# Modulation weights of layer 0 loaded as f32 halves, the second block of x loaded behind them, and a new order of the work

**Profiler page.** How to read it: one execution, slowest core, us unless ns; L and a number is a source line. 1 busy time by engine, 2 the same in 40 slices (tenths; PEclk the granted TensorE clock), 3 DMA queues, 4 the chain that set the end, 5 groups by cost and what they waited for, 6 DMA issues and landing times.

```text
span 682.1 us, 14136 instructions; the slowest of 8 cores (676.4 to 682.1 us)
## 1 busy us (share of the span) xinstructions
PE 601.9 (88%) x4528; PEld 357.4 (52%) x4528; DVE 444.6 (65%) x777; ACT 475.1 (70%) x839; POOL 246.2 (36%) x302
## 2 busy tenths in 40 slices
PE   0029999989999999999997699999999999998895
PEld 0026566647665765544543456665656656455442
DVE  0304667679889888976785842655647566566876
ACT  2608998989999987764652814767667685667685
POOL 6000318537375655325410003042331423404374
PEclk9999999999999999997998799999999999998998
DMA  8999508740653323527789394221517226235544
GB/s 233 192 169 227 101 1 127 114 94 15 126 104 86 56 63 52 100 48 201 211 252 228 111 151 78 56 48 55 113 36 147 47 55 109 57 100 166 190 168 180
DMA packets 41796, 79.56 MB, mean 117 GB/s; under 512 B 3534, under 2 KB 28778, under 8 KB 38908
## 3 DMA queue, kind: packets, MB, share of 16 engines
q0 software_dynamic: 7408, 40.16, 32.7%
q1 hardware_dynamic: 34316, 38.50, 18.1%
HBM read 90.47 MB, written 22.04 MB: 165 GB/s over the span
## 4 chain that ended last, share of the span: by engine, by line
PE 71%; DMA 10%; DVE 8%; issue 5%; ACT 5%; POOL 1%; DVEq 0%; ACTq 0%; SPq 0%; POOLq 0%
PE P L622 20%; DMA mem<-ada_w 6%; PE P L799 6%; PE S L622 5%; PE O L622 4%; PE P L753 4%; DMA mem<-x 3%; PE Y L622 2%; PE Y L753 2%; PE O L638 2%; PE X L622 2%; PE O L893 2%; PE X L753 2%; PE Y L859 2%; PE S L871 2%
## 5 line engine op out<-in xcount | busy, mean ns | idle before, releaser
L622 PE MATMUL P<-hT,mem 128*128 128x512 bf16 x688 | 162.2, 383 | 3.4 <-ACT mem L1209 2.0
L622 PEld LDWEIGHTS P<-hT,mem 128*128 128x128 bf16 x688 | 66.1, 99 | 77.9 <-issue 10.0
L1910 POOL TENSOR_TENSOR mem<-mem 128x512 bf16<-128x512 f32 x24 | 27.7, 1156 | 138.6 <-ACT mem L1248 132.2
L1807 POOL TENSOR_TENSOR xe<-mem,zero 128x8 f32<-128x8 f32 x36 | 11.8, 334 | 110.0 <-DVE mem L1468 109.7
L1630 DVE TENSOR_TENSOR mem<-P,mem 128x512 bf16<-128x512 f32 x32 | 21.9, 683 | 40.9 <-PE P L622 40.9
L1468 DVE TENSOR_TENSOR_SCAN mem<-consts_sb,mem 128x516 f32<-128x516 f32 x36 | 46.0, 1276 | 3.7
L799 PE MATMUL P<-mem,hT 128*128 128x256 bf16 x384 | 45.3, 273 | 0.2 <-DVE mem L1633 0.2
L799 PEld LDWEIGHTS P<-mem,hT 128*128 128x128 bf16 x384 | 37.5, 98 | 5.3 <-issue 0.5
L1880 POOL TENSOR_TENSOR ogT<-ogT,mem 128x512 bf16<-128x512 bf16 x24 | 30.6, 1282 | 26.4 <-ACT mem L1159 26.2
L1652 DVE TENSOR_TENSOR mem<-S,mem 128x512 bf16<-128x512 f32 x48 | 32.7, 684 | 11.3 <-PE S L871 11.2
L1005 ACT ACTIVATE mem<-mem 128x1024 bf16<-128x1024 f32 x17 | 17.9, 1054 | 30.7 <-DVE mem L1562 29.0
(11 more groups left out here) (394 smaller groups left out, 1531.4 us busy)
## 6 DMA issues: line engine op xcount, KB each, us to landing
mem<-ada_w POOLq DMA_DIRECT2D x12, 1024.0 KB, 13.0
y<-mem SPq DMA_DIRECT2D x14, 512.0 KB, 6.2
mem<-x POOLq DMA_DIRECT2D x3, 2048.0 KB, 18.9
mem<-w_h POOLq DMA_DIRECT2D x6, 1024.0 KB, 10.2
mem<-x SPq DMA_DIRECT2D x12, 512.0 KB, 5.9
mem<-w_h POOLq DMA_DIRECT2D x8, 768.0 KB, 8.7
mem<-w_v POOLq DMA_DIRECT2D x8, 512.0 KB, 8.9
mem<-w_o POOLq DMA_DIRECT2D x4, 1024.0 KB, 12.0
```

Source lines behind the costliest of these rows:

```text
L622: mm = eng.matmul(bank[:, :], lhsT=W[:, kc, c0:c0 + 128], rhs=hT[:, kc, tok0:tok0 + 512], start=kc == 0, stop=kc == 7)
L1910: eng.tensor_tensor(out=rs1, in0=r1[n % 2], in1=gates(h)[:, p * 512:(p + 1) * 512], op=ALU.mult).then_inc(*g_w.up((h, p)))
```

**Old kernel.**

| what | value |
|---|---|
| median of 3 runs | 686.96 us |
| the profiled execution: its own time | 683.67 us |
| the profiled execution: span of its slowest core (core 7) | 682.1 us |
| mean granted TensorE clock of core 7, share of full speed | 0.977 |
| busy: PE / DVE / ACT / POOL | 601.9 / 444.6 / 475.1 / 246.2 us |
| software queue (issued by GpSimd) | 40.16 MB, 32.7% of 16 engines' span |

**Computes.**

```python
# even layer (0): HGRN2 and GLA heads; odd layer (1): retention; x is (tokens, 1024)
def rms_norm(x, w):
    return x * lax.rsqrt(jnp.mean(x * x, axis=-1, keepdims=True) + EPS) * w
for l in range(2):
    sh, sc, g = jnp.split(silu(cond) @ ada_w[l] + ada_b[l], 3, axis=-1)   # modulation
    h = rms_norm(x, norm_w[l]) * (1.0 + sc) + sh
    out, states = even_mixer(h, ...) if l == 0 else odd_mixer(h, ...)     # h @ w_in, scans, @ w_out
    x = x + g * out
y = rms_norm(x, final_norm_w)
```

**Change tried.**

- Each group of `ada_w` of layer 0 is loaded as two f32 halves (8 KB a partition) into rows free at that time, and made bf16 on the chip: seven halves by VectorE, half 5 by ScalarE. TensorE waits on these conversions.
- x of quarter 2 is issued by ScalarE into its own queue. x of quarter 0 is issued by GpSimd after the weights of pair 0; x of quarter 1 only after all conversions by VectorE. Only quarter 2 is normed ahead of the modulation; the squares of quarter 0 become list entries `s0` to `s3`.
- Decay tables and bounds are made after the conversions. The four outputs of a bank of `O` are accumulated with all own terms first.
- `ORDER` is new for all four engines (its first lines are shown).

```diff
 ORDER = {
     "PE": """
-        h04 h06 h05 h03 h01 h02 h07 h00 h24 h25 h21 h26 h22 h20 h27 b00 h23 a00 a02 v04 g020 b02 v05 g000 q00 v00 h12 h14 h13 h15 h16 h17 h11 h10 g100 a10 q01
...
+        h24 h26 h20 h22 h21 h25 h23 h27 a02 h01 b02 h03 h05 h02 h04 v04 h07 q02 h06 h00 g020 b12 h13 b00 a00 g100 h15 S0210 h12 h16 h14 v05 h11 h17 g000 T021
+        h10 a12 q00 a01 m10 T020 b01 K021 v02 g110 a11 q01 a10 S0200 b10 K020 q10 q12 S0000 T000 g010 b11 O020 S0100 T010 m11 v01 T011 v03 v00 K011 T001 v12
...
     "ACT": """
-        h06 h04 h02 h00 h24 h20 h22 b00 h26 a00 L001 L000 s5 s7 s6 v04 s4 v05 e1 a02 b02 g000 q00 g020 v00 h12 h14 h16 h10 g100 X000 L020 L021 X001 b01 a01
...
+        h20 h26 h24 s0 s1 s3 s2 h22 e0 s4 s6 s5 s7 e1 a02 b02 L021 h02 h04 v04 h00 h06 L020 X021 q02 g020 a00 b12 b00 g100 X020 h16 h12 L000 L121 h14 v05 L001
...
+        hT_rows = hT[:, :, :].rearrange("p k t -> p (k t)").bitcast(F32)
+        ogT_rows = ogT[:, :, :].rearrange("p k t -> p (k t)").bitcast(F32)
+        ada_f = [hT_rows[:, 2048 * i:2048 * (i + 1)] for i in range(3)] + [ogT_rows[:, 2048 * i:2048 * (i + 1)] for i in range(3)] + \
+            [at(86112 + 8192 * i, 2048) for i in range(2)]
...
-        first_blocks = [4 * q + j for q in QORD[:2] for j in range(4)]
+        first_blocks = [4 * q + j for q in QORD[:1] for j in range(4)]
...
-        ld_m0 = [line("ld_ada0_%d" % i, ["a"], 16) for i in range(4)]
+        ld_m0 = [line("ld_ada0_%d" % i, ["a"], 16) for i in range(8)]
...
                 for cg in range(4):
-                    pe.wait_ge(*ld_m0[cg].end())
+                    pe.wait_ge(*d_ca.at({0: 1, 1: 3, 2: 4, 3: 7}[cg]))
+                    if cg == 2:
+                        pe.wait_ge(*a_ca.at(5))
                     columns(O[cg // 2][:, (cg % 2) * 24:(cg % 2) * 24 + 24], ada0[cg]).then_inc(*p_m0.up(cg))
...
                     own = [(v0[g % 2][:, b, vc:vc + 128], PT[d][q][s][:, j * 128:(j + 1) * 128]) for d in range(2)]
-                    turn = own + terms if j % 2 == 0 else terms + own
-                    for t, (st, r) in enumerate(turn):
-                        mm = eng.matmul(out, lhsT=st, rhs=r, start=t == 0, stop=t == len(turn) - 1)
+                    sums.append((out, own, terms))
+                for out, own, terms in sums:
+                    for t, (st, r) in enumerate(own):
+                        mm = eng.matmul(out, lhsT=st, rhs=r, start=t == 0 and out is sums[0][0], stop=False)
+                for out, own, terms in sums:
+                    for t, (st, r) in enumerate(terms):
+                        mm = eng.matmul(out, lhsT=st, rhs=r, start=False, stop=t == len(terms) - 1 and out is sums[3][0])
                 mm.then_inc(*p_o0.up(e))
...
+            def ada_half(i):
+                act.wait_ge(*ld_m0[i].end())
+                eng.copy(out=flat(ada0[i // 2])[:, 2048 * (i % 2):2048 * (i % 2 + 1)], in_=ada_f[i]).then_inc(*a_ca.up(i))
...
+            eng.dma_start(out=xq[QORD[0]], in_=x_d[512 * QORD[0]:512 * (QORD[0] + 1), :].rearrange("(b p) n -> p b n", p=128)).then_inc(*ld_x[QORD[0]].up("x"))
             setup()
             norm0()
+            ada_half(5)
+            tables()
...
+            def ada_half(i):
+                dve.wait_ge(*ld_m0[i].end())
+                eng.tensor_scalar(out=flat(ada0[i // 2])[:, 2048 * (i % 2):2048 * (i % 2 + 1)], in0=ada_f[i], scalar1=1.0, scalar2=None,
+                                  op0=ALU.mult).then_inc(*d_ca.up(i))
...
             setup()
-            retention_tables()
+            for i in range(4):
+                ada_half(i)
             for b in first_blocks:
                 normed_x(b)
+            for i in (4, 6, 7):
+                ada_half(i)
+            bounds()
+            retention_tables()
             adaln0()
+            retention_flags()
             handlers = {"c": normed0, "h": modulate0, "X": scans0, "M": decayed0, "K": chain0, "S": mask0, "O": gated0, "J": gated_out, "Y": residual, "N": normed1, "H": modulate1}
...
             def load_m0(cg):
-                eng.dma_start(out=flat(ada0[cg]), in_=ada_w_d[0, cg]).then_inc(*ld_m0[cg].up("a"))
+                for hf in range(2):
+                    eng.dma_start(out=ada_f[2 * cg + hf], in_=ada_w_d[0, cg, :, 2048 * hf:2048 * (hf + 1)]).then_inc(*ld_m0[2 * cg + hf].up("a"))
...
-            load_x(QORD[0])
-            load_x(QORD[1])
             for cg in range(4):
                 load_m0(cg)
             load_h0(0)
+            load_x(QORD[1])
             load_v0(0)
+            setup()
+            pool.wait_ge(*d_ca.end())
             load_x(QORD[2])
             load_h0(1)
             load_v0(1)
             eng.dma_start(out=flat(Wl), in_=w_low_d).then_inc(*ld_l.up("l"))
-            setup()
             handlers = {"E": ends0, "C": keys0, "A": gains0, "B": flagged0, "K": states0, "R": scaled0}
@@ -2064,7 +2103,7 @@
```

More of the change, by code:

```diff
@@ L103 @@
     "PE": """
-        h04 h06 h05 h03 h01 h02 h07 h00 h24 h25 h21 h26 h22 h20 h27 b00 h23 a00 a02 v04 g020 b02 v05 g000 q00 v00 h12 h14 h13 h15 h16 h17 h11 h10 g100 a10 q01
-        b01 a01 v03 S0000 b10 T001 v01 b11 q02 v02 S0010 l42 T000 l41 T011 S0110 m10 g010 q10 K000 a12 b12 a11 K011 T010 S0100 T020 K001 v13 v10 K010 K020 q12
-        g110 O000 q11 S0210 S0200 T021 l40 O010 g120 b21 K021 T100 R010 a21 K100 v14 T111 O020 m11 T110 a20 S1100 S1110 v15 R000 S1000 q22 K110 b20 a22 b22
-        K111 T101 g200 q21 S1210 K101 S1010 T120 S1200 m12 q20 O110 b31 T121 v12 K120 K121 T211 v11 O100 S2110 g210 g220 S2100 a30 T210 a31 T201 R110 T200
@@ new lines @@
+        h10 a12 q00 a01 m10 T020 b01 K021 v02 g110 a11 q01 a10 S0200 b10 K020 q10 q12 S0000 T000 g010 b11 O020 S0100 T010 m11 v01 T011 v03 v00 K011 T001 v12
+        K000 R020 S0010 S1200 K001 K010 a22 S0110 T120 g120 q11 O000 a20 O010 v10 S1000 T100 T111 v11 S1110 R010 b22 b21 K100 b20 K120 m12 T110 a21 T101 q21
+        K111 S1010 g210 g220 T121 K110 S1100 R000 v15 K101 b31 q20 O110 v13 q22 S1210 O100 q31 K121 T211 a31 S2110 a32 O120 T210 a30 S2000 T200 v14 K211 m13
+        v24 K200 S2100 R120 K210 R110 R100 g200 g310 b30 T220 g300 b32 S2200 K220 T221 v20 S2210 g320 K221 T201 q32 K201 O210 S2010 q30 l42 O220 O200 v25
@@ new lines @@
+        S3200 T311 T320 y42 R210 g400 S3110 g420 S3210 T321 k41 K311 l41 z42 K320 K321 l40 q41 q42 S3000 z41 y40 T300 S3010 R220 z40 T310 S3100 k42 T301 g410
+        K300 k40 v23 K301 y52 y41 K310 O320 v21 q40 R200 z52 T420 g421 v30 O300 v34 O310 k52 v33 R320 q52 S4210 S4201 S4200 g401 T421 v22 S4000 S4211 K420
+        g411 T401 S4001 T400 T411 K421 y50 v35 S4011 K411 v31 R300 T410 K401 R310 S4110 z51 q51 K400 S4101 z50 k51 y51 S4100 O420 O421 S4111 S4010 g520 g521
+        v32 S5211 T521 K410 R420 S5200 O400 q50 R400 T520 k50 O410 O411 m04 S5201 R410 O401 R421 S5210 g511 g510 K521 T511 K520 S5001 S5010 T501 S5110 R401
@@ L116 @@
+        g501 g500 T500 K511 S5111 K501 R411 m05 O520 S5000 O521 n11 R521 K500 n01 R520 n10 T510 S5011 S5101 n00 S5100 K510 O501 O500 J80 J81 J91 R500 R501 J90
+        Ja1 Ja0 O510 Jb0 Jb1 O511 J00 J01 J11 R510 H21 J10 J21 J20 R511 H25 H26 J30 H23 H20 J31 J41 J40 J51 H22 J50 J61 H03 J60 J70 J71 H04 H00 H01 H07 H06
+        H27 H02 H24 H13 H17 H15 H14 H16 H11 H10 H05 H12
     """,
     "ACT": """
-        h06 h04 h02 h00 h24 h20 h22 b00 h26 a00 L001 L000 s5 s7 s6 v04 s4 v05 e1 a02 b02 g000 q00 g020 v00 h12 h14 h16 h10 g100 X000 L020 L021 X001 b01 a01
@@ L119 @@
[L119 to L126, removed]
@@ L127 @@
-        O501 R500 R501 Ya Y9 O510 Yb O511 R510 n01 Y0 R511 Y1 Y2 H22 Y3 Y4 Y5 H20 H04 Y6 H26 H00 Y7 H24 H02 H06 H14 H10 H16 H12
+        h20 h26 h24 s0 s1 s3 s2 h22 e0 s4 s6 s5 s7 e1 a02 b02 L021 h02 h04 v04 h00 h06 L020 X021 q02 g020 a00 b12 b00 g100 X020 h16 h12 L000 L121 h14 v05 L001
+        A02 h10 g000 T021 a01 a12 q00 b01 X000 v02 L010 T020 L120 L011 X001 X010 q01 g110 a10 a11 L110 X011 L100 b10 q12 T000 q10 b11 g010 O020 T010 L111 X120
+        v03 T011 A00 v01 L101 v00 T001 R020 v12 X100 X111 a22 q11 O000 T120 a20 g120 X110 O010 v10 T100 L220 L200 X101 A10 v11 T111 A12 X121 R010 b20 b22 b21
@@ new lines @@
+        L201 L211 T110 q21 T101 a21 g210 g220 R000 T121 L210 X211 L221 O110 v15 X210 v13 q20 q22 O100 b31 q31 L311 A20 X200 X220 T211 a31 T210 O120 a32 a30
+        T200 X221 v14 L320 v24 L300 L310 R120 R110 X201 R100 T220 A22 g310 g200 b32 g300 b30 L321 T221 L301 v20 T201 X311 g320 O210 q32 q30 X320 l42 O220 O200
+        X321 X310 T311 v25 R210 y42 T320 A30 g400 T321 g420 A32 k41 X300 X301 z42 l40 L420 q41 l41 L421 q42 y40 z41 z40 T300 L401 T310 R220 X420 T301 k42 g410
+        L400 k40 v23 y41 L411 y52 O320 X421 q40 v21 R200 L410 g421 A42 O300 T420 z52 X400 v30 O310 v33 v34 R320 X401 L521 k52 q52 T421 X410 X411 g401 v22 T401
@@ L128 @@
+        g411 T411 A40 v35 L520 T400 y50 v31 T410 R300 z51 R310 L500 z50 L501 q51 X520 O420 X521 k51 O421 L511 y51 g521 g520 v32 L510 O400 T521 A52 R420 R400
```

(54 more changed lines are left out.)

**After the run.** Slower: a run takes 1.4% more time than it did.

The changed kernel took 695.25 us (median of 4 runs, 692.0 to 697.38) beside 685.86 us for the kernel before (4 runs): ratio 1.0136, 95% interval 1.0086 to 1.0185. The loss is 9.4 us on the slowest core. In some executions of these kernels cores of a die are granted a lower clock and take some per cent longer: the ratios leave such executions out where others remain, the medians of the experiments do not. The profiled execution took 697.38 us, with a span of 695.8 us.

What follows compares the result with a forecast made beforehand. The prediction took the kernel, where the change acts, to be bound by its first loads, with the DMA engines full; 5 us of loss less about 1 us won back gave 687 + 4 = 691 us, range 681 to 698.

Steps and rivals of the forecast that it cites:

- Bytes, not type, set the arrival of the weights: Opening loads: f32 is read either way; with 2 MB of x taken out, the modulation weights end at about 40.2 us.
- The last conversion: End of the modulation weights: converting the last half to bf16 costs about 1.4 us, two blocks at 0.69 us.
- 5.8 us sooner: Opening stage: modulation is ready at about 41.6 us, 5.8 us sooner, which is then given back.
- Arrival of x: Loads after the modulation weights: quarter 0 of x comes at 53.4 us, quarter 1 at about 63 us, as before.
- The rival: Opening loads: f32 halves and two queues move data over 10% faster, 5.8 us stay, about 681 us; chance of faster 0.25.
- blamed ScalarE's list: ScalarE, opening stage: squares ahead of h22 and a02's eviction move the first projection to near 59, the eviction to about 69 us.
- 5 us of loss: TensorE from the modulation to 69 us: some 14 us of work done where it had been 19.5, taken as 5 us lost.
- about 1 us won back later by the new order: After the opening stage: the new order of work recovers about 1 us of the loss.
- The sums of O: Accumulation of O: the new grouping of its terms costs nothing.

**Why the prediction was right in its sign and near in its size, and where it failed.**

**Main cause.** The change slows the kernel by 9.4 us (695.25 against 685.86 us) through two things.

First, the new order bunches four large weight loads around the initial states of pair 3, two loads of 64 KB on SyncE's queue (the state load), which take 16 to 19 us to land on five of eight cores instead of 2 to 3; VectorE waits 4.5 to 6.1 us for them and TensorE's clock falls. From the store of pair 2's end states to that of pair 4 it is 69.1 to 69.5 us on these five cores and 64.0 to 64.1 us on the other three, so this costs the slowest core about 5 us. With two of the weight loads issued some 20 us later it was 64.0 to 64.1 us on all eight cores and the kernel took 691.23 us (ratio 1.0136 to 1.0099); in a variant with ScalarE's list mended the same move brought the ratio from 1.0159 to 1.0093. In time the move gives 2.5 to 4.5 us; where the rest of the 5 us goes was not followed.

Second, TensorE starts late. At 100 us it has been busy 47.15 us on core 7, where it had been busy 55.67 us. Two things hold it, and either alone is enough. One is x of quarters 0 and 1 behind the weights. The other is the squares of x ahead of the first projections in ScalarE's list. With the old loads and the squares moved back the store of pair 2's end states starts at 199.7 us; with the squares left in place at 204.9; with the new loads and the squares moved back at 204.7 to 206.2; with both as the change has them at 205.3 to 206.2. In time, with both weak places of the lists mended, the new loads give a ratio of 1.0093 where the old loads give 1.0035: about 4 us. The remainder of the 9.4 us, about 1 to 3 us, was not parted.

**Bytes, not type, set the arrival of the weights.** The prediction took 10 MB at 3.5 us a MB and had them end at 40.2 us; they ended at 40.14. The last conversion took 1.24 us where 1.4 was forecast. The multiplications of the last group for the modulation start at 41.61 instead of 47.40 us, 5.8 us sooner, as forecast.

**Arrival of x.** Quarter 0 was forecast at 53.4 us and its first square ran at 53.42; quarter 1 at about 63, and it came at 64.54. The first projection was forecast near 59 and started at 58.80; its eviction near 69 and ran at 70.89. The rival, that f32 halves and two queues move data over 10% faster, did not happen: 10 MB took 34.72 us where 12 MB had taken 42.41, 3.5 us a MB both times.

**Right place, half the cause.** The prediction blamed ScalarE's list: the squares of late x ahead of `h22` (the last block of quarter 2 on that list) and of the eviction of `a02` (the first projection). The traces show these waits as forecast. But with both squares moved back the kernel took 695.67 us, and the cores spared by the late state load ended where such cores had before the move. The units next in TensorE's list need the normed x of quarter 0, so the waits of 12.0 and 3.6 us became 3.1, 8.4 and 4.1 us. Under the old loads, where quarter 0 is early, the same list does hold TensorE up, for 7.4 us; moving the squares and two weight loads together brought 693.16 to 687.14 us. The squares alone bring the store of pair 2's end states 5.2 us forward, and without the late load the way to pair 4 is 5 us shorter on five cores; so only some 6 of 10 us last to the end, and where the rest goes was not followed.

**A step that failed: "5 us of loss".** The prediction compared TensorE's work up to 69 us, 14 against 19.5 us. The 14 us were right, 13.88 us of busy time on core 1, but part of it ran at half clock, and the comparison stopped ahead of the end of TensorE's wait at 71.6 us. Up to 76 us it was 18.25 against 27.36 us, and at 100 us core 7 lacked 8.5 us. The term was too small by some 4 us.

**The other step that failed: "about 1 us won back later by the new order".** Where the state load was not late the new order wins back far more: core 7 lacks 8.5 us of TensorE's work at 100 us and ends 2.1 us later, so some 6 us came back. On five cores the state load takes about 5 us of that again, which the prediction did not have at all: it says nothing of the order of the large loads that GpSimd issues after the opening stage. Both terms were too small, with opposite signs, so that 691 us came within 4.3 us of 695.25 is in part luck. The three cores spared by the late state load end at 681.8 to 684.2 us.

With TensorE fed useless multiplications through the gap it took 1.89 us again, but the time went only from 691.23 to 690.34 us, and the store of pair 2's end states started at 205.4 instead of 205.3 us: TensorE met the next wait sooner. No gain is shown.

**The sums of O.** That regrouping them costs nothing held. From the store of pair 2 to that of pair 4, on cores without a late state load, it took 64.1 us with the old sums and 64.1 us with the new ones, under the same lists.

**Still open.** Why the state load lands in 6 to 9 us on three cores and in 16 to 19 us on the others, with one program and not on the same five cores in each variant. The Trainium skill, "DMA: Bandwidth & Descriptors", section "Queues, rings and completion order", states that each DMA engine takes turns between the queues that have work, a packet at a time. By that a small load on another queue than the weights should pass them quickly; the three cores at 5.7 to 9.3 us fit this better than core 1, where it landed at 227.3 us, together with the last of the weights (issued at 212.88, 14.3 us). On SyncE's queue it stands just behind a store of end states, and on core 1 that store took 18.5 us too, on core 3 7.3 us; store and load were not parted. The kernel before has such a delay as well, at a place where nothing waits for it: the initial states of pair 0, issued near 32 us while the modulation weights stream in, took 14.7 to 15.4 us on all eight cores.

**What to carry to other kernels.**

Moving a load later only moves the wait unless the work that follows in each engine's list can do without it; sum the bytes ahead of every consumer, not of the first alone. When the order of work is searched anew, look at where the large background loads fall: three or four issued together can hold up a small load on another queue that a chain needs. When two things hold up the same stretch, mend each alone and both together: here either alone cost about 5 us and both cost hardly more, so that mending one showed nothing. And compare cores: the same program lost 1 us on one and 15 us on another, and the slowest sets the time.

**What the runs showed of the hardware.**

- Loads of 64 KB on SyncE's queue took 2.0 to 3.1 us when large loads were 10 to 25 us apart, up to 19.1 us among four issued in 14 us (two of the four moved away: 5.7 to 8.7 us), and 14.7 to 15.4 us in the stream of the first weights.
- Loading f32 and converting on the way moved 167 GB/s as counted in bf16 from 20 to 47.3 us, at most 334 GB/s read; plain f32 moved 303 GB/s between 20 and 40 us. Leaving out the conversion made the load no faster.
- To make bf16 of a 128x2048 f32 block took VectorE 1.23 us and ScalarE 1.90 us.
- With the new loads under the old lists, the clock stood at 0.81 in stretches from 100 to 250 us while TensorE was busy 10.00 of 10 us (120 to 130 us) and 24.00 of 24 us (200 to 224 us), on core 3 of the profiled execution. The mean clock was below 0.94 on all eight cores of three executions out of six and on four or six cores of the other three. In the profiled one TensorE had waited several times up to 85 us and was dense after that. What brings it on was not tried. The Trainium skill, "TensorE: Matmul & The Clock Gate", Part 1, states a third level of 13/16 of the full clock that holds for a whole die. The 0.81 agrees with its size; one execution with cores 4 to 7 undisturbed and cores 0 to 3 at 0.931 to 0.933 in the mean agrees with its extent, while another execution, with cores 2 to 5 slow and 0, 1, 6 and 7 not, does not.
